# Splitting the 64-column score products of a chunked recurrence into 32-column ones

### What is the reference?

```python
b = jnp.cumsum(gn, axis=-2)                       # within a chunk of 64
b_mid = b[..., mid:mid + 1, :]
a = jnp.einsum('bhtd,bhsd->bhts', qn * jnp.exp(b - b_mid), kn * jnp.exp(b_mid - b))
a = jnp.where(causal, a, 0.0)
o = (jnp.einsum('bhts,bhsv->bhtv', a, vn)
     + jnp.einsum('bhtd,bhdv->bhtv', qn * jnp.exp(b), s_prev))
s_new = (jnp.exp(b_last)[..., 0, :, None] * s_prev
         + jnp.einsum('bhsd,bhsv->bhdv', kn * jnp.exp(b_last - b), vn))
...
z = h @ w_in[i]
x = x + merged @ w_out[i]
x = x + jnp.square(jax.nn.relu(h @ w_up[i])) @ w_down[i]
x = x + jax.nn.sigmoid(x @ w_ple_gate[i]) * (p[i] @ w_ple_proj[i])
```

### Which lines change?

The 64-column product of each block is issued as two products of 32 weight columns, one for output rows 0-31 and one for 32-63, each just ahead of the product of L722 that writes other columns of the same output rows. What is computed, and from which buffers, stays; per call 20 products become 24, and the signal to VectorE now sits on the last product of L722.

```diff
                 for i in range(4):
+                    hh, t = divmod(i, 2)
                     for s0, nt in HALVES:
+                        if s0 < CHUNK:
+                            pe.matmul(bank(name)[s0:s0 + HALF, i * P + CHUNK:(i + 1) * P],
+                                      ke[:, hh, KE0 if t == 0 else KE2, s0:s0 + HALF],
+                                      qe[:, 2 * hp + hh, QE1 if t == 0 else QE3, :], start=True, stop=True,
+                                      skip_group_check=True)
                         mm = pe.matmul(bank(name)[s0:s0 + HALF, i * P + s0:i * P + s0 + nt],
                                        hd[:, i * P + s0:i * P + s0 + HALF],
                                        he[:, i * P + s0:i * P + s0 + nt], start=True, stop=True,
                                        skip_group_check=True)
-                for i in range(4):
-                    hh, t = divmod(i, 2)
-                    mm = pe.matmul(bank(name)[0:CHUNK, i * P + CHUNK:(i + 1) * P],
-                                   ke[:, hh, KE0 if t == 0 else KE2, :],
-                                   qe[:, 2 * hp + hh, QE1 if t == 0 else QE3, :], start=True, stop=True,
-                                   skip_group_check=True)
                 mm.then_inc(full(name), 1)
```

### What did one profiled run look like?

How to read it: one execution, slowest core, us unless ns; L and a number is a source line. 1 busy time by engine, 2 the same in 40 slices (tenths; PEclk the granted TensorE clock), 3 DMA queues, 4 the chain that set the end, 5 groups by cost and what they waited for, 6 DMA issues and landing times.

```text
span 1762.9 us, 22796 instructions
## 1 busy us (share of the span) xinstructions
PE 1734.0 (98%) x8277; PEld 1434.9 (81%) x8277; DVE 1088.1 (62%) x1436; ACT 905.7 (51%) x1152; POOL 20.6 (1%) x77
## 2 busy tenths in 40 slices
PE   7999999999999999999999999999999999999996
PEld 6888788888888888888888888888888888888885
DVE  6657776776757766577686454555555555555564
ACT  6556546554555545555456544444444444444453
POOL 4000000000000000000000000000000000000000
PEclk9999999999999999999999999999999999999998
DMA  6655555555655556555556666666666666665553
GB/s 220 200 171 174 148 165 177 159 166 168 190 178 158 166 168 190 178 159 166 168 181 208 186 186 190 191 191 187 193 184 192 189 190 183 193 187 186 174 187 111
DMA packets 162715, 315.32 MB, mean 179 GB/s; under 512 B 10097, under 2 KB 10418, under 8 KB 162482
## 3 DMA queue, kind: packets, MB, share of 16 engines
q1 hardware_dynamic: 161584, 312.01, 58.5%
q10 hardware_dynamic: 1026, 1.87, 0.3%
HBM read 311.74 MB, written 2.10 MB: 178 GB/s over the span
## 4 chain that ended last, share of the span: by engine, by line
PE 96%; DVE 2%; ACT 1%; issue 0%; DMA 0%; SPq 0%; DVEq 0%; ACTq 0%
PE acc L638 30%; PE acc L639 30%; PE acc L644 30%; PE turn L665 2%; PE turn L707 1%; PE turn L683 1%; PE turn L696 1%; DVE w_lo L1218 1%; ACT w_hi L894 1%; PE turn L755 0%; DMA w_raw<-in_w_in_dram 0%; PE turn L728 0%; PE turn L722 0%; DVE x_sb L1295 0%; PE turn L762 0%
## 5 line engine op out<-in xcount | busy, mean ns | idle before, releaser
L1218 DVE TENSOR_TENSOR w_lo<-w_raw,w_hi 128x1024 fp32r<-128x1024 f32 x588 | 720.1, 1225 | 612.4 <-ACT w_hi L894 608.7
L894 ACT ACTIVATE w_hi<-w_raw 128x1024 fp32r<-128x1024 f32 x588 | 623.1, 1060 | 700.8 <-PE acc L644 690.8
L638 PE MATMUL acc<-w_hi,hT_hi 128*128 128x512 f32 x1568 | 624.7, 398 | 6.5 <-ACT w_hi L894 4.0
L639 PE MATMUL acc<-w_hi,hT_lo 128*128 128x512 f32 x1568 | 612.5, 391 | 0.0
L644 PE MATMUL acc<-w_lo,hT_hi 128*128 128x512 f32 x1568 | 419.8, 389 | 0.0
L638 PEld LDWEIGHTS acc<-w_hi,hT_hi 128*128 128x128 f32 x1568 | 295.6, 189 | 68.3 <-ACT w_hi L894 4.4
L639 PEld LDWEIGHTS acc<-w_hi,hT_lo 128*128 128x128 f32 x1568 | 295.8, 189 | 59.9 <-issue 0.4
L644 PEld LDWEIGHTS acc<-w_lo,hT_hi 128*128 128x128 f32 x1568 | 294.3, 188 | 61.7
L638 PE MATMUL acc<-w_hi,mT_hi 128*128 128x512 f32 x512 | 205.5, 401 | 0.0
L639 PE MATMUL acc<-w_hi,mT_lo 128*128 128x512 f32 x512 | 199.7, 390 | 0.0
L644 PE MATMUL acc<-w_lo,mT_hi 128*128 128x512 f32 x512 | 137.3, 390 | 0.0
(11 more groups left out here) (209 smaller groups left out, 898.7 us busy)
## 6 DMA issues: line engine op xcount, KB each, us to landing
w_raw<-in_w_in_dram SPq DMA_DIRECT2D x232, 512.0 KB, 3.7
w_raw<-in_w_up_dram SPq DMA_DIRECT2D x128, 512.0 KB, 3.7
w_raw<-in_w_down_dram SPq DMA_DIRECT2D x128, 512.0 KB, 3.9
w_raw<-in_w_out_dram SPq DMA_DIRECT2D x64, 512.0 KB, 4.5
w_raw<-in_w_ple_gate_dram SPq DMA_DIRECT2D x32, 512.0 KB, 3.9
x_sb<-in_x_dram SPq DMA_DIRECT2D x8, 256.0 KB, 7.8
w_raw<-in_w_ple_proj_dram SPq DMA_DIRECT2D x4, 512.0 KB, 3.9
out_dram<-x_sb SPq DMA_DIRECT2D x3, 512.0 KB, 4.7
```

What stands on the lines that cost most here:

```text
L638: pe.matmul(a, hi[:, k, t, :], w_hi[:, s, kk, :], start=first and kk == 0, stop=False)
L639: pe.matmul(a, lo[:, k, t, :], w_hi[:, s, kk, :], start=False, stop=False)
L894: act.activation(w_hi[:, n % W_SLOTS], w_raw[:, n % RAW_SLOTS], ACT.Copy)\
L1218: dve.tensor_tensor(w_lo[:, n % W_SLOTS], w_raw[:, n % RAW_SLOTS], w_hi[:, n % W_SLOTS].bitcast(F32), ALU.subtract).then_inc(w_lo_ready, 1)
```

### What were the times without the change?

| | |
|---|---|
| median of 3 runs | 1765.84 us (1765.23 to 1767.95) |
| the profiled execution's own time | 1764.62 us |
| its span in the profile | 1762.9 us |
| TensorE matmul busy | 1734.0 us, 98% |
| TensorE weight load busy | 1434.9 us, 81% |
| VectorE busy | 1088.1 us, 62% |
| ScalarE busy | 905.7 us, 51% |
| mean granted TensorE clock | 0.996 of full |

### What was predicted before the run?

The prediction took TensorE as the limit where the change acts. A saving of 0.25 us per call, 2.0 us over eight calls, with the other stages untouched, gave 1763.8 us, between 1760.5 and 1766.5.

### Faster or slower?

The edit hardly moved the run time (-0.17%).

The changed kernel takes 1762.90 us, median of 21 runs (1761.68 to 1765.75), against 1765.65 us of the kernel before in the same series: a ratio of 0.9983, 95% interval 0.9977 to 0.9990. The medians are 2.75 us apart, 0.16%. One of the 21 executions of the kernel before took 5831.84 us; the medians don't depend on it. The profiled execution took 1761.69 us, with a span of 1760.0.

The account below looks back on a forecast made before the run.

Parts of the forecast that it names:

- TensorE sets the time, so what a call saves comes off the end: At the score products TensorE is the limit, its matmuls leaving no gap, so its saving shortens the kernel: 2.0 us.
- A narrow record costs 18 ns: In each score call, 48 narrow records at 18 ns take 0.87 us, saving 0.32 us, taken as 0.25 for shared rows.
- The passage from narrow to wide goes away: In each score call, the change takes away the passage from 32-column to 64-column products; no separate size was given.
- The strongest other side: In the score calls, narrow products on the same rows go at 76 ns: 4.9 us more, 1770.7 us; called unlikely.
- The reason given against it: Within each narrow score product, two records already follow each other on the same rows at a mean of 18 ns.
- The other stages are untouched: Outside the score products nothing changes; no gain or loss was counted there.
- That the time moves by less than 0.2%: For the whole kernel, a time within 0.2% of before, given a chance of 0.66.

### Why was the prediction nearly right in size and partly wrong in its reasons?

The kernel gained 2.75 us (ratio 0.9983, 0.9977 to 0.9990). **The main cause has two parts. About 1.4 us come from the eight calls of the score products, chiefly since splitting the 64-column products takes away the one change of width inside a call; about 1.0 us comes from the loop over the MLP's weights, which at the new program length no longer fetches its instructions again in its second and third round.** The last 0.3 us between the medians isn't assigned; in the profiles the first weight product starts up to 0.7 us earlier or 0.5 us later than before, whatever the kernel. With the products split but left behind the others, in the old order, a call took 1.01 us, as in the changed kernel, against 1.19 before, and the kernel 1762.07 us against 1765.03. With four products a call taken out of the changed kernel the calls stayed at 1.01 us, but the instruction packets went from 54 back to 71, TensorE had gaps of 0.59 and 0.47 us at the loop's turns, and the kernel took 1764.41 us, 1.5 us more than the changed one by the medians of two series, 0.8 us of it at the turns.

*TensorE sets the time, so what a call saves comes off the end.* Right. Over the runs the calls ranged from 0.83 to 2.01 us, and the kernels from 4.3 us less to 8.4 us more than before, as eight calls and the two turns of the loop would have it, to within 0.8 us.

*A narrow record costs 18 ns, so 48 of them take 0.87 us and a call saves 0.32, cut to 0.25 for rows that collide.* This is the term that was mis-sized, and its mechanism was wrong. It measured 0.18 us a call, 1.4 us in all instead of 2.0. The 18 ns were a mean over a stretch of 0.58 us that held the passage to the wide products, and over four groups of output rows that work side by side; no record had that price. With the same 48 records on better balanced output rows a call took 0.83 us. A block (two heads by two halves of the sequence make four of them in a call) takes as long as its most loaded group of 32 output rows: 0.23 us in the changed kernel, for four records of 64 streamed columns on rows 0-31. Before, the narrow products of a block took 0.11 us and its two wide records, at one per 0.06 us, another 0.12, which is the same 0.23. So hardly anything was gained in streaming.

*The passage from narrow to wide goes away.* It was named, but given no price of its own; it is 0.14 of the 0.18 us that a call gained, and the other 0.04 isn't assigned. Before, the first wide record started 0.15 us behind the last narrow one, and the second wide one 0.1 us behind that, where the later ones followed at 0.06. When the same products were put in an order with seven changes of width instead of one, the call rose from 1.19 to 2.01 us, 0.14 us for each change. The Trainium skill, in TensorEngine Tiling (Array Packing), section Tiling Modes, says that changing the tiling mode, and not just the tile, drains TensorE, and that different tiles load and multiply in parallel. The traces agree with the second: on different rows, records start 0.01 us apart. With the first they agree in the 0.14 us a change; whether TensorE is empty by then they don't show, as the ends of matmuls are modelled.

*The strongest other side: narrow products on the same rows at 76 ns each, 1770.7 us.* It didn't come. 76 ns was 0.61 us divided by eight records and held the slow first record and the passage to the weight matmul as well; on the same rows a record of 64 streamed columns takes 0.06 us, wide or narrow. The reason given against it was wrong all the same: records on the same rows do not follow each other every 18 ns, and the wide ones, said hardly to overlap, started every 0.06 us while each lasted 0.22. What kept the loss away is that the two halves of a split product write different rows and run side by side.

*The other stages are untouched.* This is the step that failed outright, by about 1.0 us at the turns of the loop, or 1.3 us if all that the calls leave is counted. Their instructions are the same, but 128 more records (64 weight loads and 64 matmuls) stand ahead of the loop on TensorE. Before, 18 instruction packets moved between 1230 and 1600 us, and TensorE's weight load sat idle for 0.23 us at the first turn, 0.40 us a little behind it and 0.83 us at the second turn, waiting for nothing that the profile shows; after, there was 1 packet and no such gap. All four kernels with 24 products a call, whose calls took 0.83 to 1.25 us, had 54 packets and spent 1.0 us less at the turns; the kernel before and three others, with 20 or 28 products, had 71 or 72. The Trainium skill, in Runtime: NRT & Kernel Launch, section Instruction fetch mechanics, says that an engine's instruction memory, 128 KiB for TensorE, is refilled in blocks of 16 KiB, and that a taken branch to a target outside the current window of two pages stalls for a fetch. The traces agree with the block (0.29 MB in 18 packets) and, in the kernels that refetch, with a stall. They disagree with the window of two pages, and the measurement decides: a round of the loop is some 1,600 weight loads and matmuls at 250 to a packet, over six packets, and the changed kernel branches back over all of them without a fetch and without a gap. The likely reading is that the loop's body just fits at one alignment and not at another. Both a shorter and a longer program refetch, they lie 256 instructions or about one packet apart, and the one that doesn't lies halfway between; no other length was run, so the reading is argued and not shown.

So 1763.8 us was close to the 1762.9 measured in part by luck: one term was too large by 0.6 us, and another that was put at nothing brought 1.0 to 1.3. That the time moves by less than 0.2% was right in the median; the interval reaches 0.23%.

### What carries over to other kernels?

Keep neighbouring small products at one tile width, and then count, for each group of 32 output rows, the columns streamed to it. For fp32 products like these the largest of those sums set the time, and the order among them hardly mattered (calls of 1.01 us either way). Don't make a price per record out of a stretch that holds a passage: 18 and 76 ns were both such quotients. In a kernel with a loop, compare the packets of the instruction queue and the gaps at the loop's turns before a gain of a tenth of a per cent is given to the edit, since the number of instructions ahead of the loop alone moved this one by about 1.0 us, and a longer program can lose it as well as a shorter one.

### What did the runs show of the hardware that was not expected?

- One change between products of 32 and 64 weight columns costs 0.14 us, more than the four narrow products of a block do (32 records of four blocks started within 0.43 us, 0.11 us a block).
- A product on output rows that are not the most loaded ones is free: eight records more on rows 96-127 left a call at 1.01 us, and eight fewer did too, while before the change, with 0.11 us a block on rows 0-31, the same eight cost 0.06 us.
- Leaving out work lost time: with four products a call fewer, the loop's later rounds fetched 17 instruction packets more, and its two turns took 0.8 us more (1.5 us by the medians of two series).
